# Another order of the expert steps, modulation rows in four column tiles, and a later wait before the first gate/up

**Profile.** One profiled execution on the slowest core, in us unless ns is written; L12 is line 12 of the kernel. 1 busy time (PEld: TensorE's weight loads), 2 busy tenths in 40 slices (PEclk: granted clock), 3 DMA queues, 4 the chain that ended last, 5 costly groups with the idle time before them and its releaser, 6 DMA issues.

```text
span 783.6 us, 10109 instructions
## 1 busy us (share of the span) xinstructions
PE 691.7 (88%) x3507; PEld 377.4 (48%) x3507; DVE 304.6 (39%) x856; ACT 145.4 (19%) x228; POOL 69.9 (9%) x111
## 2 busy tenths in 40 slices
PE   4689999499799999999999999969997998982762
PEld 3246656277445454455454464525443554541342
DVE  2319953322743424544343344223432343321153
ACT  3030111400702112121121121111111121111102
POOL 4000001450101001001001001000100010000000
PEclk9899999789999999999999999989998999997967
DMA  9998523791629996999999999999999999999602
GB/s 284 402 401 344 215 80 135 292 376 60 246 65 382 374 400 273 415 422 421 417 419 415 419 420 418 419 420 420 419 420 421 417 418 417 419 395 418 206 1 60
DMA packets 48394, 261.79 MB, mean 334 GB/s; under 512 B 6839, under 2 KB 10543, under 8 KB 23367
## 3 DMA queue, kind: packets, MB, share of 16 engines
q1 hardware_dynamic: 41954, 249.87, 79.2%
q0 software_dynamic: 5904, 10.68, 3.7%
q10 hardware_dynamic: 485, 0.57, 0.2%
HBM read 264.47 MB, written 4.12 MB: 343 GB/s over the span
## 4 chain that ended last, share of the span: by engine, by line
PE 70%; DMA 16%; DVE 3%; SPq 3%; issue 2%; ACT 1%; POOL 1%; DVEq 0%; ACTq 0%
PE gu_ps L1583 26%; DMA gu_w<-in_w_up 16%; PE y_ps L1622 11%; PE bank L1559 4%; PE y_ps L1431 3%; PE bank L1560 3%; PE gu_ps L1431 3%; PE bank L1407 3%; PE bank L1431 3%; PE gu_ps L1548 3%; PE bank L1374 2%; PE y_ps L1407 2%; PE gu_ps L1374 2%; PE y_ps L1374 1%; SPq L494 1%
## 5 line engine op out<-in xcount | busy, mean ns | idle before, releaser
L1583 PE MATMUL gu_ps<-gu_w,xg 128*32 128x512 f32 (+2 forms) x1072 | 234.2, 625 | 32.0 <-DMA gu_w<-in_w_up 32.0
L1583 PEld LDWEIGHTS gu_ps<-gu_w,xg 128*32 128x32 f32 (+2 forms) x1072 | 81.4, 138 | 181.2 <-issue 181.2
L1622 PE MATMUL y_ps<-d_w,hidT 128*32 128x512 f32 (+2 forms) x560 | 124.4, 598 | 0.7 <-ACT hidT L767 0.7
L1107 DVE TENSOR_TENSOR hidg<-silg,gu_ps 128x256 f32<-128x256 f32 x34 | 21.0, 618 | 203.0 <-ACT silg L765 203.0
L1559 PE MATMUL bank<-scat,y_lo 128*128 128x288 f32 x272 | 87.3, 339 | 2.6 <-DVE y_lo L1190 2.6
L1560 PE MATMUL bank<-scat,y_hi 128*128 128x288 f32 x272 | 77.0, 298 | 0.0
L1275 DVE TENSOR_TENSOR acc<-bank,acc 128x288 f32<-128x288 f32 x128 | 58.6, 457 | 38.5 <-PE bank L1560 34.2
L647 POOL DMA_INDIRECT x_rows<-h_rows,slot_i x32 | 33.8, 1057 | 440.3 <-DVE slot_v L1174 440.3
L1190 DVE SCALAR_TENSOR_TENSOR y_lo<-y_ps,slot_v,y_hi 128x1024 fp32r<-128x1024 f32 x32 | 41.1, 1284 | 73.5 <-ACT y_hi L776 73.5
L1622 PEld LDWEIGHTS y_ps<-d_w,hidT 128*32 128x32 f32 (+2 forms) x560 | 40.5, 135 | 56.7 <-issue 55.3
L776 ACT ACTIVATE y_hi<-y_ps,slot_v 128x1024 fp32r<-128x1024 f32 x32 | 35.7, 1114 | 140.7 <-PE y_ps L1622 140.7
(11 more groups left out here) (332 smaller groups left out, 586.8 us busy)
## 6 DMA issues: line engine op xcount, KB each, us to landing
gu_w<-in_w_gate SPq DMA_DIRECT2D x64, 1024.0 KB, 17.2
gu_w<-in_w_up SPq DMA_DIRECT2D x64, 1024.0 KB, 21.4
d_w<-in_w_down SPq DMA_DIRECT2D x64, 1024.0 KB, 22.5
ada<-in_w_ada SPq DMA_DIRECT2D x6, 4096.0 KB, 18.6
w_in_sb<-in_w_in SPq DMA_DIRECT2D x1, 4608.0 KB, 26.5
w_out_sb<-in_w_out SPq DMA_DIRECT2D x1, 4096.0 KB, 12.8
w_in_sb<-in_w_in SPq DMA_DIRECT2D x1, 3072.0 KB, 37.4
x_keep<-xT SPq DMA_DIRECT2D x1, 1152.0 KB, 4.1
```

Source lines behind the costliest of these rows:

```text
L1583: ins = nc.tensor.matmul(gu_ps[rows_of_part[t], 0, :], tokens_of(step, t, k), gu_w[part.slot][:, :, k, :], start=(k == 0), stop=(k == C - 1))
L1622: ins = nc.tensor.matmul(y_ps[rows_of_part[t], cols], hidT[:, f, rows_of_part[t]], d_w[part.slot][:, f, cols], start=(f == 0), stop=(f == ...
```

**Starting point.**

| | us |
|---|---|
| median of 3 runs | 786.7 |
| lowest, highest | 782.76, 786.83 |
| the profiled execution's own time | 785.62 |
| its span (first to last instruction) | 783.6 |
| TensorE busy | 691.7 (88%) |
| VectorE busy | 304.6 (39%) |
| ScalarE busy | 145.4 (19%) |
| mean rate of transfers over the span | 334 GB/s |

**Reference program.**

```
mod = silu(c) @ w_ada + b_ada                 # c: 9 rows; w_ada: 1024 x 6144, six groups of 1024
sh_m, sc_m, g_m, sh_f, sc_f, g_f = split(mod)
h = rms_norm(x) * (1 + sc_m) + sh_m
proj = h @ w_in                               # 1024 x 2176, split among three mixers
x = x + g_m * (mixers(proj) @ w_out)
h = rms_norm(x) * (1 + sc_f) + sh_f
scores = sigmoid(h @ w_router)                # 64 experts, 8 chosen for each token
for each expert e:
    hid = silu(h @ w_gate[e]) * (h @ w_up[e])     # 1024 x 256 each
    x = x + g_f * gate[:, e] * (hid @ w_down[e])  # 256 x 1024
x = x + g_f * shared_expert(h)
y = rms_norm(x)
```

**Patch.** Three edits:

1. `ORDER` becomes a string of 30 letters. The first five steps stay, and so does the set of steps; the other 29 are taken in another order. In the order before, the four-part steps stand at 6, 11, 16, 21, 26, 29, 32 and 33, in the new one at 5, 8, 12, 18, 22, 24, 31 and 33. With the order the slots change.
2. The rows of a modulation group are computed in four column tiles, each a quarter of the weights' columns (256), where there were two with 512. `mod_row` gets 105 partitions of 256 columns, is copied by four instructions and turned by two transposes for four.
3. The wait of TensorE for `ht5` moves from ahead of step 0's gate/up to ahead of step 0's down product. Ahead of gate/up stands a wait for the copy of the router's scores, which comes earlier.

```diff
--- before.py
+++ after.py
@@ -52,7 +52,7 @@
 POS = len(CAPS)
 MAXO = T * 8 // HALF + FIXED + QUART // 2
 SLOTS = 6
-ORDER = "NWQWN"
+ORDER = "NQWWQNNWQWNWWNQWNWQNQWWWNNWQWQ"
 RING = 3
 OVER_STEP = 6
 N_SEQ_ALL = NSEQ + 1
@@ -257,7 +257,7 @@
         sq1 = at(152, "sq1", [P, C, T])
         sq2 = at(179, "sq2", [P, C, T])
         hT = at(176, "hT", [P, C, T])
-        mod_row = at(199, "mod_row", [32 + N_SEQ_ALL, D // 2])
+        mod_row = at(199, "mod_row", [96 + N_SEQ_ALL, D // 4])
         h1T = at(170, "h1T", [P, C, T])
         ua = at(179, "ua", [P, CA, WA + NSEQ * LA])
         ba = at(182.75, "ba", [P, CA, T])
@@ -695,8 +695,10 @@
                 ps = ready(f"row{g}")
                 if before is not None:
                     act.wait_ge(psum_full, J.full(before))
-                nc.scalar.activation(mod_row[0:N_SEQ_ALL, :], ps[0:N_SEQ_ALL, :], ACT.Copy)
-                nc.scalar.activation(mod_row[32:32 + N_SEQ_ALL, :], ps[32:32 + N_SEQ_ALL, :], ACT.Copy).then_inc(act_read, 1)
+                for q in range(4):
+                    ins = nc.scalar.activation(mod_row[32 * q:32 * q + N_SEQ_ALL, :], ps[32 * q:32 * q + N_SEQ_ALL, 0:D // 4],
+                                               ACT.Copy)
+                ins.then_inc(act_read, 1)
 
             copy_rows(1, None)
             copy_rows(0, "mod1")
@@ -835,10 +837,10 @@
 
             def take_mod(g):
 
-                ps = ready(f"mod{g}")[:, 0:2 * P].rearrange("p (n h s) -> p h n s", n=C // 2, h=2)[:, :, :, 0:N_SEQ_ALL]
-                nc.vector.tensor_tensor(mod[:, g, :, :].rearrange("p (h n) s -> p h n s", h=2), ps,
-                                        badaT[:, g, :].rearrange("p (h n) -> p h n", h=2).unsqueeze(3)
-                                        .broadcast_to([P, 2, C // 2, N_SEQ_ALL]), ALU.add).then_inc(dve_read, 1)
+                ps = ready(f"mod{g}")[:, 0:2 * P].rearrange("p (n q s) -> p q n s", n=2, q=4)[:, :, :, 0:N_SEQ_ALL]
+                nc.vector.tensor_tensor(mod[:, g, :, :].rearrange("p (q n) s -> p q n s", q=4), ps,
+                                        badaT[:, g, :].rearrange("p (q n) -> p q n", q=4).unsqueeze(3)
+                                        .broadcast_to([P, 4, 2, N_SEQ_ALL]), ALU.add).then_inc(dve_read, 1)
                 dve.wait_ge(dve_read, J.read(f"mod{g}"))
 
             def norm_factor(i, scale_group):
@@ -1403,18 +1405,19 @@
                 for k in range(C):
                     if k == C // 2 and between is not None:
                         mod_of(between)
-                    for h in range(2):
-                        ins = nc.tensor.matmul(ps[32 * h:32 * h + N_SEQ_ALL, :], cT[:, k, :],
-                                               ada[slot][:, k, h * 512:h * 512 + 512], start=(k == 0), stop=(k == C - 1))
+                    for q in range(4):
+                        ins = nc.tensor.matmul(ps[32 * q:32 * q + N_SEQ_ALL, 0:D // 4], cT[:, k, :],
+                                               ada[slot][:, k, q * (D // 4):(q + 1) * (D // 4)], start=(k == 0),
+                                               stop=(k == C - 1))
                 done(ins)
 
             def mod_of(g):
 
                 ps = start(f"mod{g}")
                 pe.wait_ge(act_read, J.read(f"row{g}"))
-                for n in range(C // 2):
-                    ins = nc.tensor.transpose(ps[:, n * 64:n * 64 + 32 + N_SEQ_ALL], mod_row[:, n * P:(n + 1) * P],
-                                              ident[0:32 + N_SEQ_ALL, 0:32 + N_SEQ_ALL])
+                for n in range(2):
+                    ins = nc.tensor.transpose(ps[:, n * P:n * P + 96 + N_SEQ_ALL], mod_row[:, n * P:(n + 1) * P],
+                                              ident[0:96 + N_SEQ_ALL, 0:96 + N_SEQ_ALL])
                 done(ins)
 
             pe.wait_ge(dve_read, J.read("cT"))
@@ -1568,7 +1571,7 @@
                 return xg[:, k, t * width:(t + 1) * width]
 
             pe.wait_ge(dve_read, J.read("mod5"))
-            pe.wait_ge(act_read, J.read(f"ht{2 * NT - 1}"))
+            pe.wait_ge(act_read, J.read("router"))
             for s, step in enumerate(STEPS_L):
                 n = len(step)
                 rows_of_part = [slice(t * P // n, (t + 1) * P // n) for t in range(n)]
@@ -1613,6 +1616,8 @@
                 pe.wait_ge(hidT_done, s + 1)
                 if s:
                     pe.wait_ge(y_lo_done, s)
+                else:
+                    pe.wait_ge(act_read, J.read(f"ht{2 * NT - 1}"))
                 for part in step:
                     pe.wait_ge(d_in[part.slot], 16 * part.load.use + 16)
                 for h in range(2):
```

**After the run.** New time over old: 0.9702, so faster.

| | before | changed |
|---|---|---|
| median, us | 784.73 (4 runs) | 761.58 (4 runs) |
| lowest, highest | 782.65, 786.83 | 760.01, 763.83 |
| the profiled execution's own time | 785.62 | 763.83 |
| span of the profiled execution | 783.6 | 761.7 |
| TensorE busy | 691.7 | 673.9 (88%) |

The changed kernel takes 0.9702 of the time before, interval 0.9672 to 0.9732: 23 us faster. The forecast was 760.0, so the total was right to 1.6 us.

What follows compares the result with a forecast made beforehand. Weight transfers bound the expert part, and TensorE's earlier work sets when their stream starts. From 785.6, 19.0 us for the earlier table and 7 for fewer holes give 759.6, called 760; own range 756 to 764.

Steps and rivals of the forecast that it cites:

- A group of rows, 3.5 us: Modulation rows: 64 records of 256 columns in four tiles at 54 ns each, 3.5 us a group for about 7.
- Groups 2 to 4, 10.4 us: Modulation groups in an unbroken row of TensorE work: 3 x 3.48 = 10.4 us gained.
- Start of the first projection, 43.5, behind `w_in`: After groups 1 and 0: starts at 43.5 for 48.72, limited by the landing of w_in's columns; 5.2 us gained.
- The price of the gap before the router: Shorter group 5 opens a 4.2 us gap; slow clock charged to the router's matmuls, 1.7 us (bounds 0 and 2.1).
- The wait of the first gate/up, 5.1: Before step 0: TensorE's 3.42 us wait and the slow clock's 1.7 us go, together 5.1 us.
- The table, 19.0 earlier: Table of experts, which starts the weight stream: ready 5.2 + 10.4 + 3.4 = 19.0 us earlier.
- The order, 7: Expert stream: fewer transfer holes save 7 us, between the queue replay's 9.2 and 5.5 scaled by the trace's deficit.
- a floor per record: Rival, modulation rows: each record costs at least 89 ns, 5.7 us a group; time 769, chance 0.13.
- order fills no hole: Rival, expert stream: a late release or returning holes leave the order without gain; time 767, chance 0.12.
- the router at full clock: Rival, more comes: router stays at full clock and the replay's 9.2 us is right; time 755.5, chance 0.10.
- renamed wait: Rival, before step 0: VectorE's late routing chain replaces the copies, the 5.1 us don't come; time 765, chance 0.03.
- serial tiles: Rival, modulation rows: four tiles run one after another, 218 ns a record, 14.0 us a group; time 815, chance 0.02.

Runs made afterwards that it cites:

- tiles alone: The kernel before with only the four column tiles for the modulation rows, old order and old wait: 773.16 us, ratio 0.9848.
- wait alone: The kernel before with only the later wait for the copies of the turned tokens: 776.88 us, ratio 0.990.
- group 5 twice: The changed kernel with the rows of modulation group 5 computed twice, the second pass overwriting the first with the same values: 757.87 us, ratio to before 0.9655.
- only steps 5 and 6 exchanged: The kernel before with only its first four-part step (6) and the single step before it (5) exchanged: 780.05 us, ratio 0.9922.
- the halves: The changed kernel with each matmul of the modulation rows cut in two of 128 columns, 128 records a group: 763.81 us in one run.
- the order alone: The kernel before with only the new order of the expert steps: 779.0 us, ratio 0.9919.
- exchanged loops: The changed kernel with the modulation rows' loops over tiles and blocks exchanged, so neighbouring matmuls share a column tile: 797.8 us, ratio to before 1.0163.

**Why the prediction was right, and where it wasn't.**

- **The bound** (transfers in the expert part, TensorE's work before it): right. The last gate/up still waits for a matrix, and the stream's length doesn't change with when it starts: 495.07, 495.2 and 495.2 us in the old order (before, tiles alone, wait alone), and 488.5 to 489.1 in all seven kernels with the new one, wherever the table came between 205 and 247.
- **A group of rows, 3.5 us**: 3.6. **Groups 2 to 4, 10.4 us**: the sums behind group 4 start at 125.35 for 140.46, 15.1 earlier, where 5.2 + 10.4 = 15.6 were forecast. Behind them the first output product takes 6.91 for 6.37, so that the router starts 14.57 earlier.
- **Start of the first projection, 43.5, behind `w_in`**: 43.59. But it takes 6.78 us for 5.83, which I had not charged. Just before it TensorE stands idle three times, 1.13, 1.74 and 1.66 us, with 4.5 us of matmuls between. That takes 0.95 off the 5.2 between these two traces. It isn't a cost of the change, though: with much the same idle times it took 4.12 with the tiles alone, and in the old rows 4.15 with the later wait alone.
- **The price of the gap before the router, 1.7 us (bounds 0 and 2.1): the step that failed.** From the router's first matmul to step 0 it takes 11.8 us in the changed kernel, 7.25 with the later wait alone and 6.9 with group 5 twice: a price of 4.6 to 4.9. Two mistakes met in it. The upper bound was half of the router's 4.29 us, but at half the clock the whole of it is added once more, so 4.29 was the bound for the router alone. And I let the low clock end with the router's matmuls, where it lasted through them and most of the 3 us of transposes, which makes the bound 7.3.
- **The wait of the first gate/up, 5.1**: 5.25 alone, 4.2 beside the tiles. In the changed kernel step 0 starts right behind the transposes and takes 7.03, as said.
- **The table, 19.0 earlier**: 15.25. The missing 3.75 are 2.9 of the gap (4.6 for 1.7), and 0.95 of the first projection, which only this pair of traces shows. Smaller differences (the output product, groups 2 to 4) cancel to 0.1.
- **The order, 7**: 6.1 (6.0 alone), between the scaled figure of 5.5 and the replay's 9.2, and nearer to the first. The replay named the right hole, the steps that wait, and even the hole at 375 with only steps 5 and 6 exchanged, but its sizes are too large, by a third here.
- **Why the total fits nonetheless:** the sum was made against the profiled execution's own time and gave 759.6. The changed kernel's profiled execution took 763.83, so it is 4.2 too low: 3.75 and 0.9 of the two parts, less the 0.6 that the end gave. But that execution was the slowest of the four; their median, 761.58, lies 2.25 below it, where I had put it 0.4 above. That is luck, and hides half of the miss. The first projection alone, the same code, differs by 2.7 us from trace to trace, more than the 1.6 us by which the total was off.
- **The rivals**: a floor per record, refuted by the halves; order fills no hole, refuted by the order alone; the router at full clock, not in this kernel, but made to come by the double group 5; renamed wait, not seen, though the slack is indeed nil; serial tiles, a real case with exchanged loops, at 797.8 and not 815.

**What to carry to other kernels.**

Work made shorter off the path can lengthen the path: where the engine next waits longer, price the slow clock over all the small work up to the next block of long matmuls, not over the first group alone. In this kernel that price reached through the router and nearly all of the transposes. A gap that can't be closed can be filled with matmuls that nobody reads, or with the work before it done twice, as long as the filling ends before the operand arrives. Matmuls with few stationary columns should alternate among column tiles and not run one tile through (57 and 177 ns here). Where a slow clock comes and goes between traces of the same code, compare the stretch that the edit touches, and not the time at which it ends. And a change to a stream with a full queue is judged by its holes, replayed with the measured rate and corrected by the trace's own deficit.

**What the runs showed that I had not expected.**

- A gap of 4.1 us before 24 small matmuls (48 records) and the transposes behind them costs 4.6 to 4.9 us in the changed kernel, more than the gap's own length. The 24 alone take 7.13, 7.72 and 7.17 us for 4.29 in the three kernels with that gap. With idle time of 0.7 us before them there is no price.
- The same code behind the same short idle times ran once at full clock and once at half: the first projection in 4.12 and 6.78 us.
- The clock row says 0.50 for five microseconds of unbroken work (190 to 195 us).
- Records of 9 x 128 in four column tiles go at 29 ns each, of 9 x 256 at 56; in one tile at a time the latter take 177.
- Extra matmuls on the busiest engine make the kernel faster, by 14 us of 761.6 with these gaps filled, while the total of TensorE's busy time rises from 673.9 to 683.4.
